# A transformer decoder step on 8 cores: the last token block of the head sums, token sums and row transposes cut from 128 columns to 8

## The chip, the cores and the metric

The kernel runs on the 8 cores of one Trainium2 chip. Every core runs the same program on its own share of the tokens, with no traffic between cores. The metric is the device time of the slowest core, in microseconds (us); the median of several runs is given.

## What is computed

The reference is one inference step of a 2-layer decoder: 2048 prompt tokens and 8 groups of 8 sample tokens, model width 1024, all in float32. Layer A is a pooling mixer with a memory cross-attention, layer B a sliding-window attention (12 query heads of 64, 4 key/value heads, window 128) with a memory cross-attention. Cut to what matters here:

```
def rms_norm(x, g):
    y = xf * lax.rsqrt(jnp.mean(xf * xf, axis=-1, keepdims=True) + EPS)
    return (y * g.astype(jnp.float32)).astype(x.dtype)

z = rms_norm(x, norm_b[j]) @ w_in_b[j]
q, gq, qm, gm = jnp.split(z, ...)
q = rope_partial(rms_norm(q.reshape(B, T, N_Q_HEADS, HEAD_DIM), q_norm[j]), pos)
k = rope_partial(rms_norm(k.reshape(B, T, N_KV_HEADS, HEAD_DIM), k_norm), pos)
```

So there is one root mean square per token over the 1024 features (the token sum), and one per token and head over the 64 features of a head (the head sum), for queries and keys of both attentions.

## The kernel before, in words

**Layout.** Everything is kept feature-major: features on the 128 partitions, tokens along the free axis. A core holds 408 token columns in layer A: 16 columns before its window, 128 of the window before its own tokens, 256 own tokens and 8 sample tokens. Keys, values and layer A's queries use 392 of them (`NKV`), layer B's queries 264 (`NQ`), the memory 256.

**Projections.** The weights come in 61 slabs of 128 output features (`P name` in the table `STEPS`). `project` (L542) does a slab as 8 chunks of 128 input features times 3 passes of split float32 (fp32r): 24 matmuls of 128x128 weights, with 256 to 408 token columns streamed. SyncE fetches a slab (512 KB) four slots ahead, ScalarE (L757) and VectorE (L935) split it in two parts.

**Sums and rows, the part that the change touches.** Sums over features must turn round the layout, so TensorE does them by blocks of tokens. In each of these functions the token block is the *stationary* operand, the one that is loaded as weights:

- `sums` (L553; `SM`, `SX`, `XS` in the table): for each block, the 128 features x 128 tokens of summed squares are the weights and a column of ones is streamed, which gives a column of 128 token sums in `ps_v`.
- `rstd_rows` (L561; `RB`): for each block, the reciprocal roots of the tokens, spread over 128 columns, are transposed, which gives rows of 128 tokens in `ps_v`. Weights are 128 tokens x 128 columns, the identity is streamed.
- `head_sums` (L570; `HS`): for each block, the squares of a head slab are the weights, and 2 columns that pick the two heads are streamed. Float32 takes two passes, so one such matmul is two loads and two matmuls of the trace. For the slabs that get a rotation, a matmul with a permutation (L574) follows.
- `head_rows` (L582; `HN`): for each block, the factors of the heads are transposed to rows in `ps_h`. A query slab has one such transpose (the rows are wanted for the sample tokens alone; the others are scaled elsewhere), a key slab one per block.

The tokens of `KVB` (0 to 392) make 4 blocks, those of `QB` (0 to 264) 3, those of `XB` (0 to 408) 5, the memory (`MB`) 2. All blocks are 128 wide: the last one starts at `NKV - P` and laps over the one before, since the sample tokens are 8 columns only. The transposes of the values (L591) already use blocks of their own, with a last one of 8 columns.

**What sets the order.** `STEPS` is a hand-written order that every engine walks through. TensorE's instructions stand in exactly this order. VectorE makes the mean (L1001), GpSimd the power -0.5 (L1233), VectorE widens the factors (L1019) and, after the transpose, multiplies (L1032 and L1029). Semaphore rings `T`, `V`, `H` guard the PSUM tensors `ps_t`, `ps_v`, `ps_h`, one user at a time. `KW n` issues n matmuls of ones (L712) while TensorE has nothing to do at the start.

Of the kernel before, what the change touches and what calls it, by code (L numbers as in the profile page):

```python
# [27 lines left out]
P = 128  # L28
# [7 lines left out]
DS = 8  # L36
# [20 lines left out]
KVB = [0, BLK, 2 * BLK, NKV - P]  # L57
QB = [at - BLK for at in KVB[1:]]
XB = [0] + [KV0 + at for at in KVB]
MB = [0, P]  # L60
# [46 lines left out]
KW 14 | P m0k0  # L107
# [121 lines left out]
def build(nc, io):  # L229
    with ExitStack() as ctx:  # L230
# [80 lines left out]
        ps_h = ctx.enter_context(nc.psum_tensor("ps_h", [P, 512], F32))  # L311

# [188 lines left out]
        def _(pe):  # L501
# [45 lines left out]
            def sums(name):  # L547

                pe.wait_ge(sums_in, SS[name])
                V.wait_free(pe, name)  # L550
                square = sum_m if name == "mem" else sum_x
                for j, at in enumerate(SS_BLOCKS[name]):
                    last = mm(ps_v[:, j:j + 1], square[:, at:at + P], ones[:, 0:1], start=True, stop=True, skip_group_check=True)  # L553
                last.then_inc(V.full[0], 1)

            def rstd_rows(name):

                pe.wait_ge(token_rstd, SS[name])
                V.wait_free(pe, name)
                for j, at in enumerate(SS_BLOCKS[name[1:]]):  # L560
                    last = tr(ps_v[:, at:at + P], rstd_t[:, SS[name] - 1, j:j + 1].to_broadcast([P, P]), ident)  # L561
                last.then_inc(V.full[0], 1)

            def head_sums(name):
# [4 lines left out]
                for j, at in enumerate(head_blocks(name)[0]):  # L569
                    last = mm(ps_t[:, 1, 2 * j:2 * j + 2], head_sq[:, slot, at:at + P], head_sel, start=True, stop=True,  # L570
                              skip_group_check=True)
# [5 lines left out]
            def head_rows(name):  # L577
# [3 lines left out]
                for j, at in enumerate([0] if name in QUERIES else head_blocks(name)[0]):  # L581
                    last = tr(ps_h[:, at:at + P], head_w[:, j * P:(j + 1) * P], ident)  # L582
# [131 lines left out]
            pe.wait_ge(consts_in, 1)  # L714
            for kind, name in STEPS:
# [212 lines left out]
        def _(dve):  # L928
# [19 lines left out]
            def variances(name):  # L948
# [3 lines left out]
                ve.tensor_scalar(rstd_t[:, i, 0:nb], ps_v[:, 0:nb], 1.0 / D, EPS, ALU.mult, ALU.add).then_inc(V.free[0], 1)  # L952
# [38 lines left out]
            def head_variance(name):  # L991
# [9 lines left out]
                mean = ve.scalar_tensor_tensor(out, by_block(ps_t[:, 1, 0:2 * nb]), scale, by_block(e).to_broadcast([P, nb, 2]),  # L1001
# [20 lines left out]
            def head_norm(name):  # L1022
# [4 lines left out]
                if name in QUERIES:  # L1027
                    rows = query_rows(name)[:, n - DS:n]
                    ve.tensor_tensor(rows, ps_h[:, P - DS:P], rows, ALU.mult).then_inc(H.free[0], 1)  # L1029
# [435 lines left out]
```

## Time and profile before

| | |
|---|---|
| median of 3 runs | 316.18 us (315.84 to 316.2) |
| the profiled execution | 316.62 us |
| its slowest core (core 5), first to last instruction | 314.8 us |
| the other cores | 311.0 to 313.7 us |
| TensorE busy, matmuls / weight loads, core 5 | 302.3 us (96%) / 279.5 us (89%) |
| VectorE, ScalarE, GpSimd busy, core 5 | 191.3, 157.4, 102.7 us |
| read from HBM | 37.65 MB |

How to read it: PE is TensorE's matmul side, PEld its weight loads, which can run beside the matmuls. All numbers are of core 5 unless a row says otherwise. 1.8 us of the profiled execution lie outside the span of its slowest core. The end of a matmul is modelled by the profiler, and its start is put down early where its weights are still being loaded; the starts of the weight loads give the better clock for TensorE, since loads and matmuls alternate strictly.

### The profile page before, as it was taken

What the parts mean: (1) busy time and instruction counts of PE and PEld (TensorE: products, weight loads), DVE (VectorE), ACT (ScalarE), POOL (GpSimd) and SP (SyncE); (2) the same over time, 40 slices, a digit from 0 to 9 for tenths busy, and PEclk for the clock granted to TensorE, in tenths of its full rate; (3) what the DMA queues carried; (4) which work ended last, traced back from release to release, by engine and by line L of the source; (5) the groups of instructions that cost most, each with busy time, mean ns of one, the idle gap of its engine ahead of it and who ended that gap; (6) DMA issues with size and microseconds to landing.
All of it is one profiled execution on the core that took longest, in us unless ns stands there. A gap on an engine that the chain in (4) does not pass through costs nothing.

```text
span 314.8 us, 5506 instructions; the slowest of 8 cores (311.0 to 314.8 us)
## 1 busy us (share of the span) xinstructions
PE 302.3 (96%) x2110; PEld 279.5 (89%) x2110; DVE 191.3 (61%) x362; ACT 157.4 (50%) x313; POOL 102.7 (33%) x101
## 2 busy tenths in 40 slices
PE   6479999999999999999999999999999999999996
PEld 6469999999889998769999999998888888897996
DVE  0576967257645678775555548746576568674561
ACT  1693883238533233433554452557646667774420
POOL 0043026422564893000221245035962552230000
PEclk9597999999999999999999999999999999999999
DMA  6998449410751242222343331444224224132391
GB/s 86 325 278 278 147 166 324 143 67 2 221 195 69 67 136 98 103 69 67 133 136 126 101 108 67 130 138 133 70 73 130 69 67 132 70 103 104 94 267 56
DMA packets 14250, 40.51 MB, mean 129 GB/s; under 512 B 2920, under 2 KB 4720, under 8 KB 14224
## 3 DMA queue, kind: packets, MB, share of 16 engines
q1 hardware_dynamic: 14224, 40.15, 40.3%
q8 instruction: 17, 0.28, 0.3%
q14 instruction: 9, 0.07, 0.1%
HBM read 37.65 MB, written 2.75 MB: 128 GB/s over the span
## 4 chain that ended last, share of the span: by engine, by line
PE 88%; ACT 3%; DMA 3%; SPq 2%; POOL 2%; issue 1%; DVE 1%; ACTq 0%; DVEq 0%; POOLq 0%
PE ps_z L542 64%; PE ps_s L631 4%; PE ps_v L678 4%; PE ps_t L648 3%; PE ps_t L570 3%; DMA raw_sb<-w 3%; PE ps_t L574 2%; SPq L455 1%; ACT split_a_sb L760 1%; PE ps_t L684 1%; PE ps_h L542 1%; PE ps_h L582 1%; ACT slabs_sb L757 1%; PE ps_s L623 1%; PE ps_s L684 1%
## 5 line engine op out<-in xcount | busy, mean ns | idle before, releaser
L542 PE MATMUL ps_z<-split_a_sb,slabs_sb 128*128 128x392 f32 (+3 forms) x744 | 127.5, 330 | 7.3 <-DVE slabs_sb L1140 5.9
L542 PEld LDWEIGHTS ps_z<-split_a_sb,slabs_sb 128*128 128x128 f32 x744 | 120.6, 193 | 10.9 <-DVE slabs_sb L1140 6.1
L542 PE MATMUL ps_z<-split_b_sb,slabs_sb 128*128 128x264 f32 (+2 forms) x672 | 97.4, 303 | 0.0
L542 PEld LDWEIGHTS ps_z<-split_b_sb,slabs_sb 128*128 128x128 f32 x672 | 93.5, 189 | 3.1 <-issue 3.0
L935 DVE TENSOR_TENSOR slabs_sb<-raw_sb,slabs_sb 128x1024 fp32r<-128x1024 f32 x59 | 78.4, 1328 | 27.9 <-ACT slabs_sb L757 27.6
L757 ACT ACTIVATE slabs_sb<-raw_sb 128x1024 fp32r<-128x1024 f32 x59 | 62.2, 1054 | 8.6 <-PE ps_z L542 6.8
L1262 POOL TENSOR_TENSOR attn_sb<-attn_sb,inv_sb 128x1024 f32<-128x1024 f32 (+2 forms) x14 | 23.6, 1689 | 41.2 <-DVE inv_sb L1074 41.2
L784 ACT ACTIVATE turned_sb<-gate_sb 128x392 f32<-128x392 f32 (+1 forms) x16 | 7.7, 481 | 28.5 <-DVE gate_sb L981 28.5
L1049 DVE TENSOR_REDUCE top_sb<-ps_s 128x4 f32<-128x1024 f32 x11 | 13.5, 1225 | 9.6 <-PE ps_s L631 9.6
L760 ACT ACTIVATE split_a_sb<-x_sb,tables_sb 128x408 fp32r<-128x408 f32 (+1 forms) x16 | 9.4, 631 | 19.0 <-DVE x_sb L1124 19.0
L857 ACT ACTIVATE attn_t_sb<-ps_t 128x1024 f32<-128x1024 f32 x11 | 11.2, 1023 | 14.7 <-PE ps_t L648 14.7
L841 ACT ACTIVATE attn_sb<-ps_s,low_sb,rq_b_sb 128x256 f32<-128x256 f32 x32 | 17.6, 561 | 1.9 <-DVE low_sb L1055 1.9
L1233 POOL TENSOR_TENSOR rq_b_sb<-rq_b_sb,power_sb 128x6 f32<-128x6 f32 x8 | 10.6, 1327 | 23.8 <-DVE rq_b_sb L1001 23.8
L1279 POOL TENSOR_TENSOR pool_area_sb<-pool_area_sb 128x423 f32<-128x423 f32 (+3 forms) x16 | 18.0, 1122 | 0.8
L1124 DVE TENSOR_TENSOR x_sb<-ps_z,x_sb 128x392 f32<-128x392 f32 (+1 forms) x15 | 7.6, 504 | 11.3 <-PE ps_z L542 11.3
L1233 POOL TENSOR_TENSOR head_r_sb<-head_r_sb,power_sb 128x4 f32<-128x4 f32 (+1 forms) x6 | 7.5, 1245 | 20.2 <-DVE head_r_sb L1001 20.2
L775 ACT ACTIVATE head_sq_sb<-ps_z 128x264 f32<-128x264 f32 (+2 forms) x16 | 6.6, 415 | 14.6 <-PE ps_z L542 14.5
L981 DVE SCALAR_TENSOR_TENSOR gate_sb<-ps_z,rstd_sb 128x392 f32<-128x392 f32 (+1 forms) x16 | 7.9, 496 | 7.7 <-PE ps_z L542 7.4
L570 PEld LDWEIGHTS ps_t<-tables_sb,head_sq_sb 128*128 128x128 f32 x96 | 12.3, 195 | 0.0
L570 PE MATMUL ps_t<-tables_sb,head_sq_sb 128*128 128x2 f32 x96 | 12.0, 241 | 0.0
L648 PE MATMUL ps_t<-tables_sb,attn_sb 128*128 128x128 f32 x88 | 11.9, 278 | 0.0
L648 PEld LDWEIGHTS ps_t<-tables_sb,attn_sb 128*128 128x128 f32 x88 | 9.6, 141 | 2.0 <-issue 1.8
(169 smaller groups left out, 327.8 us busy)
## 6 DMA issues: line engine op xcount, KB each, us to landing
raw_sb<-w SPq DMA_DIRECT2D x59, 512.0 KB, 3.4
x_sb<-x SPq DMA_DIRECT2D x2, 816.0 KB, 9.2
y<-x_sb SPq DMA_DIRECT2D x8, 132.0 KB
gate_sb<-memx SPq DMA_DIRECT2D x4, 256.0 KB, 8.4
mixw_sb<-mix SPq DMA_DIRECT2D x1, 896.0 KB, 6.5
raw_sb<-w SPq DMA_DIRECT2D x2, 256.0 KB, 9.4
km_s_sb<-mem_ks SPq DMA_DIRECT2D x1, 512.0 KB, 5.5
vm_s_sb<-mem_vs SPq DMA_DIRECT2D x1, 512.0 KB, 6.9
```

The lines of the kernel that those rows point to most:

```text
L542: last = mm(bank[:, 0:n], slabs[:, s % SPLIT_SLOTS, ws, kc, :], src[:, xs, kc, col:col + n], start=(i == 0 and ws + xs == 0), stop=(i == K ...
L570: last = mm(ps_t[:, 1, 2 * j:2 * j + 2], head_sq[:, slot, at:at + P], head_sel, start=True, stop=True, skip_group_check=True)
L631: last = mm(ps_s[:, par, c * 256:(c + 1) * 256], w["q"][ROWS[par], w["c0"] + c, cols], keys, start=w["mem"] is not None, stop=True, skip_g ...
L648: last = tr(ps_t[:, kc, e * P:(e + 1) * P], attn[:, i, e, kc * P:(kc + 1) * P], ident)
L678: last = mm(ps_v[ROWS[par], c * P:(c + 1) * P], vals, attn_t[:, i, kc, par * 2 + c, :], start=(kc == 0), stop=(kc == 1), skip_group_check= ...
L757: f(slabs[:, s % SPLIT_SLOTS, 0], raw[:, s % RAW_SLOTS], ACT.Copy).then_inc(high_in, 1)
L841: last = f(attn[:, i, e, :], ps_s[:, e // 2, (e % 2) * 256:(e % 2 + 1) * 256], ACT.Exp, bias=low[:, i, e:e + 1], scale=unit_factors(name)[ ...
L935: ve.tensor_tensor(slabs[:, s % SPLIT_SLOTS, 1], raw[:, s % RAW_SLOTS], slabs[:, s % SPLIT_SLOTS, 0].bitcast(F32), ALU.subtract).then_inc( ...
L1049: own(ve.tensor_reduce(top[:, i, :], ps_s[:, :, :].rearrange("p r (c n) -> p (r c) n", c=2), AX.X, ALU.max))
L1233: return tt(a, a, power[:, 0:a.shape[1]], ALU.pow)
L1262: tt(p_, p_, r, ALU.mult).then_inc(attn_in, 1)
L1279: own(tt(dst[:, start:UW], src[:, start:UW], src[:, start - half:UW - half], ALU.add))
```

## The change

The lists of blocks hold pairs of start and width now, and the last block of `KVB`, `QB` and `XB` is the 8 sample tokens alone. Everything that loops over blocks takes the width. The sums move to 8 columns of their own in `ps_t` and `ps_v`, since 120 of the partitions of the last column are not written any more and VectorE still reads all 128; two matmuls of ones fill these columns once at the start, and one of the 14 matmuls of `KW 14` goes. Memory slabs keep their two blocks of 128.

```
-KVB = [0, BLK, 2 * BLK, NKV - P]
-QB = [at - BLK for at in KVB[1:]]
-XB = [0] + [KV0 + at for at in KVB]
-MB = [0, P]
+KVB = [(0, P), (BLK, P), (2 * BLK, P), (NKV - DS, DS)]
+QB = [(at - BLK, n) for at, n in KVB[1:]]
+XB = [(0, P)] + [(KV0 + at, n) for at, n in KVB]
+MB = [(0, P), (P, P)]
...
-KW 14 | P m0k0
+KW 13 | P m0k0
...
+        square_sums, token_sums = ps_t[:, 1, 448:448 + 2 * len(KVB)], ps_v[:, 448:448 + 2 * len(KVB)]
...
-                for j, at in enumerate(SS_BLOCKS[name]):
-                    last = mm(ps_v[:, j:j + 1], square[:, at:at + P], ones[:, 0:1], start=True, stop=True, skip_group_check=True)
+                for j, (at, w) in enumerate(SS_BLOCKS[name]):
+                    last = mm(token_sums[0:w, j:j + 1], square[:, at:at + w], ones[:, 0:1], start=True, stop=True, skip_group_check=True)
...
-                for j, at in enumerate(SS_BLOCKS[name[1:]]):
-                    last = tr(ps_v[:, at:at + P], rstd_t[:, SS[name] - 1, j:j + 1].to_broadcast([P, P]), ident)
+                for j, (at, w) in enumerate(SS_BLOCKS[name[1:]]):
+                    last = tr(ps_v[:, at:at + w], rstd_t[0:w, SS[name] - 1, j:j + 1].to_broadcast([w, P]), ident[0:w, 0:w])
...
-                for j, at in enumerate(head_blocks(name)[0]):
-                    last = mm(ps_t[:, 1, 2 * j:2 * j + 2], head_sq[:, slot, at:at + P], head_sel, start=True, stop=True,
+                for j, (at, w) in enumerate(head_blocks(name)[0]):
+                    last = mm(square_sums[0:w, 2 * j:2 * j + 2], head_sq[:, slot, at:at + w], head_sel, start=True, stop=True,
...
-                for j, at in enumerate([0] if name in QUERIES else head_blocks(name)[0]):
-                    last = tr(ps_h[:, at:at + P], head_w[:, j * P:(j + 1) * P], ident)
+                for j, (at, w) in enumerate([(0, DS)] if name in QUERIES else head_blocks(name)[0]):
+                    last = tr(ps_h[:, at:at + w], head_w[0:w, j * P:(j + 1) * P], ident[0:w, 0:w])
...
             pe.wait_ge(consts_in, 1)
+            for spare in (square_sums, token_sums):
+                mm(spare, ones[:, :], ones[:, 0:2 * len(KVB)], start=True, stop=True, skip_group_check=True)
```

On VectorE the readers take the new places and the same shapes (`token_sums` at L952, `square_sums` at L1001, `ps_h[:, 0:DS]` at L1029).

No step changes its place in the order. What changes are the sizes of 14 blocks of sums and 14 transposes, and the two matmuls at the start. In the rows below a matmul is written as output <- inputs, then rows x columns of the output and a count. The change puts 2 lines ahead of TensorE's functions, so L553, L561, L570, L574, L582 and L542 read L555, L563, L572, L576, L584 and L544 there.

TensorE, layer A, from the token sums of x to the scores of unit A0 (`SX x`, `HS aq0`, `P au0`, `RB rx`, `HS aq1`, `P am0`, `HN aq0`, `SC A0`), before:

```order
L553 MATMUL ps_v<-ones_sb,sum_x_sb 128x1 x5
L570 MATMUL ps_t<-tables_sb,head_sq_sb 128x2 x4
L542 MATMUL ps_z<-split_a_sb,slabs_sb 128x408 x24
L561 MATMUL ps_v<-tables_sb,rstd_t_sb 128x128 x5
L570 MATMUL ps_t<-tables_sb,head_sq_sb 128x2 x4
L542 MATMUL ps_z<-split_a_sb,slabs_sb 128x392 x24
L582 MATMUL ps_h<-tables_sb,head_w_sb 128x128
L631 MATMUL ps_s<-km_sb,turned_sb 128x256 x4
```

and with the change:

```order
L555 MATMUL ps_v<-ones_sb,sum_x_sb 128x1 x4
L555 MATMUL ps_v<-ones_sb,sum_x_sb 8x1
L572 MATMUL ps_t<-tables_sb,head_sq_sb 128x2 x3
L572 MATMUL ps_t<-tables_sb,head_sq_sb 8x2
L544 MATMUL ps_z<-split_a_sb,slabs_sb 128x408 x24
L563 MATMUL ps_v<-tables_sb,rstd_t_sb 128x128 x4
L563 MATMUL ps_v<-tables_sb,rstd_t_sb 128x8
L572 MATMUL ps_t<-tables_sb,head_sq_sb 128x2 x3
L572 MATMUL ps_t<-tables_sb,head_sq_sb 8x2
L544 MATMUL ps_z<-split_a_sb,slabs_sb 128x392 x24
L584 MATMUL ps_h<-tables_sb,head_w_sb 128x8
L633 MATMUL ps_s<-km_sb,turned_sb 128x256 x4
```

Each of the first four groups of small matmuls now ends in one with 8 rows or 8 columns of output, and the single transpose ahead of the scores has 8 columns.

TensorE, the keys of layer B (`XS 0`, `HS bk0`, `P bk1`, `RB r0`, `HN bk0`, `HS bk1`), before:

```order
L553 MATMUL ps_v<-ones_sb,sum_x_sb 128x1 x4
L570 MATMUL ps_t<-tables_sb,head_sq_sb 128x2 x4
L574 MATMUL ps_t<-head_t_sb,tables_sb 128x392
L542 MATMUL ps_z<-split_a_sb,slabs_sb 128x392 x24
L561 MATMUL ps_v<-tables_sb,rstd_t_sb 128x128 x4
L582 MATMUL ps_h<-tables_sb,head_w_sb 128x128 x4
L570 MATMUL ps_t<-tables_sb,head_sq_sb 128x2 x4
L574 MATMUL ps_t<-head_t_sb,tables_sb 128x392
```

and with the change:

```order
L555 MATMUL ps_v<-ones_sb,sum_x_sb 128x1 x3
L555 MATMUL ps_v<-ones_sb,sum_x_sb 8x1
L572 MATMUL ps_t<-tables_sb,head_sq_sb 128x2 x3
L572 MATMUL ps_t<-tables_sb,head_sq_sb 8x2
L576 MATMUL ps_t<-head_t_sb,tables_sb 128x392
L544 MATMUL ps_z<-split_a_sb,slabs_sb 128x392 x24
L563 MATMUL ps_v<-tables_sb,rstd_t_sb 128x128 x3
L563 MATMUL ps_v<-tables_sb,rstd_t_sb 128x8
L584 MATMUL ps_h<-tables_sb,head_w_sb 128x128 x3
L584 MATMUL ps_h<-tables_sb,head_w_sb 128x8
L572 MATMUL ps_t<-tables_sb,head_sq_sb 128x2 x3
L572 MATMUL ps_t<-tables_sb,head_sq_sb 8x2
```

Here four groups of small matmuls stand behind each other, and each of them now ends in a narrow one.

TensorE, layer B's queries (`HS bqm1`, `HN bqm0`, `P bq1`, `HS bq0`, `HN bqm1`, `SC M0`), before:

```order
L570 MATMUL ps_t<-tables_sb,head_sq_sb 128x2 x3
L582 MATMUL ps_h<-tables_sb,head_w_sb 128x128
L542 MATMUL ps_z<-split_b_sb,slabs_sb 128x264 x24
L570 MATMUL ps_t<-tables_sb,head_sq_sb 128x2 x3
L574 MATMUL ps_t<-head_t_sb,tables_sb 128x264
L582 MATMUL ps_h<-tables_sb,head_w_sb 128x128
L631 MATMUL ps_s<-km_sb,pool_area_sb 128x256 x4
```

and with the change:

```order
L572 MATMUL ps_t<-tables_sb,head_sq_sb 128x2 x2
L572 MATMUL ps_t<-tables_sb,head_sq_sb 8x2
L584 MATMUL ps_h<-tables_sb,head_w_sb 128x8
L544 MATMUL ps_z<-split_b_sb,slabs_sb 128x264 x24
L572 MATMUL ps_t<-tables_sb,head_sq_sb 128x2 x2
L572 MATMUL ps_t<-tables_sb,head_sq_sb 8x2
L576 MATMUL ps_t<-head_t_sb,tables_sb 128x264
L584 MATMUL ps_h<-tables_sb,head_w_sb 128x8
L633 MATMUL ps_s<-km_sb,pool_area_sb 128x256 x4
```

The three blocks of the head sums become two of 128 and one of 8, and the transpose behind them is 8 wide.

## Rows read from the trace of the kernel before

**Rows 1.** Page, parts 1, 2 and 4.

```profile
PE 302.3 (96%) x2110; PEld 279.5 (89%) x2110; DVE 191.3 (61%) x362; ACT 157.4 (50%) x313; POOL 102.7 (33%) x101
...
PEclk9597999999999999999999999999999999999999
...
PE 88%; ACT 3%; DMA 3%; SPq 2%; POOL 2%; issue 1%; DVE 1%; ACTq 0%; DVEq 0%; POOLq 0%
```

**Rows 2.** Waits of PE, from 30 us on: us in total, times, longest.

```profile
PE ps_z L542 <- DVE split_a_sb L1118: 0.6, 1, 0.6
PE ps_h L582 <- DVE head_w_sb L1019: 0.2, 1, 0.2
```

**Rows 3.** Weight loads, 184.0 to 186.2 us: start, us, engine, line, columns x rows, count.

```profile
184.52 0.97 PEld L570 LDWEIGHTS ps_t<-tables_sb,head_sq_sb 128*128 128x128 f32 x8
185.41 0.30 PEld L574 LDWEIGHTS ps_t<-head_t_sb,tables_sb 128*128 128x128 f32 x2
```

**Rows 4.** Weight loads, 286.5 to 288.5 us, values of unit Ws.

```profile
286.81 0.30 PEld L664 LDWEIGHTS ps_v<-attn_t_sb,v_old_sb 128*128 128x128 f32 x2 [0.21 <-ACT attn_t_sb L855]
287.16 0.29 PEld L665 LDWEIGHTS ps_v<-attn_t_sb,v_new_sb 8*128 8x128 f32 x2
287.51 0.30 PEld L664 LDWEIGHTS ps_v<-attn_t_sb,v_old_sb 128*128 128x128 f32 x2
```

**Rows 5.** Weight loads, 100.3 to 101.3 us, transposes of unit As.

```profile
100.87 0.19 PEld L641 LDWEIGHTS ps_t<-tables_sb,attn_sb 32*128 32x128 f32 x2 [0.17 <-issue]
101.10 0.30 PEld L542 LDWEIGHTS ps_z<-split_a_sb,slabs_sb 128*128 128x128 f32 x2
```

**Rows 6.** Weight loads, 87.2 to 88.9 us, scores of unit As.

```profile
87.07 0.47 PEld L648 LDWEIGHTS ps_t<-tables_sb,attn_sb 128*128 128x128 f32 x4
87.70 0.57 PEld L607 LDWEIGHTS ps_s<-km_s_sb,qbd_m_sb 128*32 128x32 f32 x4 [0.17 <-issue]
88.68 0.30 PEld L542 LDWEIGHTS ps_z<-split_a_sb,slabs_sb 128*128 128x128 f32 x2 [0.41 <-issue]
```

**Rows 7.** Weight loads, 285.4 to 286.0 us, transposes of unit Ws.

```profile
285.67 0.14 PEld L643 LDWEIGHTS ps_t<-tables_sb,attn_sb 96*128 96x128 f32 x1 [0.17 <-issue]
285.72 0.09 PEld L644 LDWEIGHTS ps_t<-tables_sb,attn_sb 96*8 96x8 f32 x1
285.81 0.30 PEld L542 LDWEIGHTS ps_z<-split_a_sb,slabs_sb 128*128 128x128 f32 x2
```

**Rows 8.** Weight loads, 197.0 to 198.3 us, transposes of the values bv0.

```profile
197.51 0.41 PEld L591 LDWEIGHTS ps_t<-tables_sb,head_t_sb 128*128 128x128 f32 x4
197.95 0.42 PEld L542 LDWEIGHTS ps_z<-split_b_sb,slabs_sb 128*128 128x128 f32 x3
```

**Rows 9.** Weight loads, 235.2 to 235.8 us, the transpose of slab bq3.

```profile
235.13 0.19 PEld L542 LDWEIGHTS ps_z<-split_b_sb,slabs_sb 128*128 128x128 f32 x1
235.27 0.14 PEld L582 LDWEIGHTS ps_h<-tables_sb,head_w_sb 128*128 128x128 f32 x1
235.38 0.54 PEld L542 LDWEIGHTS ps_z<-split_b_sb,slabs_sb 128*128 128x128 f32 x4
```

**Rows 10.** PE, 67.2 to 68.5 us, the transpose of slab aq0 and the scores of A0.

```profile
67.55 0.27 PE L582 MATMUL ps_h<-tables_sb,head_w_sb 128*128 128x128 f32 x1
67.75 0.92 PE L631 MATMUL ps_s<-km_sb,turned_sb 64*128 64x256 f32 x6
```

**Rows 11.** PE, 0 to 20 us, core 5.

```profile
1.05 5.35 PE L712 MATMUL ps_s<-ones_sb 128*128 128x128 f32 x28 [1.05 <-DVE pool_area_sb L1132]
12.28 4.53 PE L542 MATMUL ps_z<-split_a_sb,slabs_sb 128*128 128x256 f32 x24 [5.87 <-DVE slabs_sb L1140]
```

**Rows 12.** PE, 4 to 13 us, core 2.

```profile
7.05 0.96 PE L542 MATMUL ps_z<-split_a_sb,slabs_sb 128*128 128x256 f32 x6
9.21 1.02 PE L542 MATMUL ps_z<-split_a_sb,slabs_sb 128*128 128x256 f32 x6 [1.19 <-DVE split_a_sb L939]
```

**Rows 13.** Busy time in 24 to 32 us, core 5: us, five engines, granted clock, DMA share, GB/s.

```profile
24.00:32.00 8.00, 8.00 (x57) 8.00 (x57) 5.49 (x15) 2.98 (x7) 2.86 (x3) 0.79 0.76 263
```

More of the change, by code:

```diff
@@ L951, in variances @@
                 i, nb = SS[name] - 1, len(SS_BLOCKS[name])
-                ve.tensor_scalar(rstd_t[:, i, 0:nb], ps_v[:, 0:nb], 1.0 / D, EPS, ALU.mult, ALU.add).then_inc(V.free[0], 1)
+                ve.tensor_scalar(rstd_t[:, i, 0:nb], token_sums[:, 0:nb], 1.0 / D, EPS, ALU.mult, ALU.add).then_inc(V.free[0], 1)
                 V.wait_read(dve, name)
@@ L1000, in head_variance @@
                 out, scale = (query_factors(name), 1.0) if name in QUERIES else (by_block(head_r[:, i, 0:2 * nb]), 1.0 / HD)
-                mean = ve.scalar_tensor_tensor(out, by_block(ps_t[:, 1, 0:2 * nb]), scale, by_block(e).to_broadcast([P, nb, 2]),
+                mean = ve.scalar_tensor_tensor(out, by_block(square_sums[:, 0:2 * nb]), scale, by_block(e).to_broadcast([P, nb, 2]),
                                                ALU.mult, ALU.add)
@@ L1028, in head_norm @@
                     rows = query_rows(name)[:, n - DS:n]
-                    ve.tensor_tensor(rows, ps_h[:, P - DS:P], rows, ALU.mult).then_inc(H.free[0], 1)
+                    ve.tensor_tensor(rows, ps_h[:, 0:DS], rows, ALU.mult).then_inc(H.free[0], 1)
                     return
```

## The prediction

> **What bounds the kernel now.** First the page: TensorE's matmul side is busy 96% of the span and makes up 88% of the chain that ended last; the other engines stand far behind, VectorE at 61% [rows 1]. Then its waits: from 30 us to the end TensorE waits 0.8 us in all for others [rows 2]. So whatever TensorE's own stream of instructions gains or loses after 30 us goes into the end time nearly whole, and the question is what a narrow block costs or saves in this stream. For that I read the starts of weight loads, since a load and its matmul alternate.
>
> The head sums show the price of a full block. Eight loads of 128x128 float32 start at 184.52 us and the next line's at 185.41 [rows 3]: 0.111 us for one. Only 2 columns are streamed, so the load is the whole price; the matmul hides behind it.
>
> Next I looked for shapes like the new ones, with few rows or few columns of weights.
> - Values of unit Ws: two loads with 128 rows, two with 8 rows, and so on. Each pair starts 0.35 us after the other [rows 4]. Two loads are 0.22 us and 48 streamed columns 0.04 us (128 are 0.107 us, below), so 0.09 us is left at each change between 128 and 8 rows, and the stream isn't hidden behind a load there either.
> - Transposes of unit As, weights of 32 rows: 0.23 us from the first load to the projection's [rows 5]. Two such loads are 0.11 us, 32 columns 0.03 us: 0.09 us is left again.
> - Scores of unit As, weights of 128 rows x 32 columns: a fifth load of L648 would have started at about 87.51 us (four at 0.109 us from 87.07), this one starts at 87.70, 0.20 us later: the last transpose's stream of 0.11 us, and 0.09. On its way out, 0.98 us are one load of 0.03 us, four streams of 256 columns (0.215 us each) and 0.09 [rows 6].
> - Scores of A0 with 64 rows come 0.20 us after the transpose ahead of them: 0.11 us of stream and 0.09 us [rows 10].
>
> So a change of the array's partition (full, 32 or 64 rows, 32 columns) lets the stream run out, waits 0.09 us, and then the next load lies open. This kernel pays that at both ends of each such group. The loads of transposes are cheaper: 0.05 to 0.06 us for 128 columns (285.67 to 285.72 us) [rows 7].
>
> **The change, part by part.** All prices are between starts of loads at the full clock.
>
> *Narrow sums* (12 head sums, 2 token sums, weights 128 rows x 8 columns). Before, the last load of a full block and the two loads of the last block: 3 x 0.111 = 0.335 us until the next line's load. Now: 0.11 for the full load, its stream of 1 or 2 columns (0.00 to 0.03), a pause of 0.09, the two narrow passes, a pause of 0.09. Nothing shows the two passes. A load of 32 columns is 0.03 us [rows 6], so one of 8 is at least 0.01: the passes are 0.02 us at least. If each narrow stream takes as much as the 32 columns of rows 5 (0.03), they are 0.07. The new total is 0.31 to 0.39, a difference of -0.02 to +0.055 a group. I take +0.02, between the ends and nearer to none, since streams fall in proportion from 256 through 128 and 48 to 32 columns. One group (bqm1's, whose transpose of bqm0 follows at once) is counted below; 13 x 0.02 = **+0.25 us** (-0.3 to +0.7).
>
> *Narrow transposes* (10 of queries, 2 of keys, 2 of rstd rows; weights 8 rows x 128 columns). Alone between projections, one costs 0.11 us today (loads at 235.27 and 235.38): its load is hidden behind the stream ahead, its stream behind the next load [rows 9]. Now: pause 0.09, open load 0.055, 8 columns 0.01, pause 0.09, and the next load of 0.11 open, 0.36 in all: +0.25. By what follows:
> - a full float32 load follows (slabs bq3, bq4, bq5, rows rx, key slab bk0): 5 x 0.25 = 1.25;
> - a transpose follows, whose load is 0.055 (rows r0, key slab bk1): 2 x 0.20 = 0.40;
> - scores with another partition follow, so that the exit is paid today already (0.20 us [rows 10]; then 0.09 + 0.055 + 0.01 + 0.09 = 0.25 from the same point): aq0, aq1, bqm1, bq0, bq1, 5 x 0.05 = 0.25;
> - the bfloat16 mask follows (bq2), its load at most as long as a transpose's: 0.16;
> - bqm0 comes right behind the narrow head sum and shares a pause: 0.09 for both.
>
> Together **+2.15 us**, up to +2.45 if 8 columns stream as long as 32.
>
> *Start.* Two matmuls of ones are added, one is taken away. The 28 passes took 5.35 us, 0.19 each [rows 11], so two passes more are up to 0.4 us. On core 5 they are hidden by the 5.87 us until the first slab is split [rows 11]. On core 2 the first projection begins at 7.05 us, right behind them, but it waits 1.19 us for VectorE soon after [rows 12]. Without that cover it would be +0.4 us there. I take 0.
>
> *Other engines.* VectorE's and GpSimd's instructions keep their shapes. Results of the transposes come some 0.15 us later, those of the sums at most 0.06; TensorE's waits of 0.8 us are all that stands close, and they are for GB and HX steps that themselves follow TensorE, so they move along and absorb nothing. After this, the bound is still TensorE.
>
> Sum: 2.15 + 0.25 + 0.1 (half of what the 8-column streams may add) = **+2.5 us**. Against the profiled execution: 316.62 + 2.5 = 319.1 us. It lies 0.44 us above the median of the runs; 316.18 + 2.5 = **318.7 us** is the forecast, with 318.0 to 319.1 as its own spread.
>
> The Trainium skill (TensorEngine Tiling (Array Packing), Key Properties) states that changing the tiling mode drains TensorE, and its list of configurations has none narrower than 32 rows or 32 columns. By that rule each narrow block here would bring a drain in and a drain out; the trace agrees, with 0.09 us in five places.
>
> **The rivals.**
> 1. *The floor.* Every narrow stream holds the array as long as 32 columns do. Then 13 x 0.055 + 2.45 = +3.15 us, **319.3 us**. Against it: no stream in the trace is shorter than 32 columns beside a change of partition, so nothing decides it. The same skill page (Instruction Overhead) gives about 60 cycles for any matmul, which would be 0.025 us; that is this case.
> 2. *All narrow blocks run in the full array: faster.* The transposes of values with 8 columns of weights show no pause: five loads' spacing from 197.51 to 197.95 us is even, 0.11 each [rows 8], and 285.72 to 285.81 neither [rows 7]. If that held for 8 columns of sums and 8 rows, 14 x 2 x (0.111 - 0.02) = 2.5 us of loads would go, and some 0.6 us of streams where no full load follows: -3.1 us, **313.1 us**. It decides at one point: whether the load behind an 8-wide block comes within 0.03 us or after 0.1. Against it: rows 4 has 8 rows and pays; rows 6 has float32 sums with 32 columns and pays.
> 3. *Half of it:* the sums run in the full array like rows 8, the transposes pay: -2.5 + 2.3 = -0.2, **316.0 us**. For it: the only 8-column blocks in the trace pay nothing, though they are transposes, and sums are not. Against it: rows 6.
> 4. *The start shifts.* The granted clock drops at the start on core 5, to 5 tenths, after it had nothing to do from 6.4 to 12.3 us [rows 1, 11]. A warm-up that ends 0.4 us later may spare or bring a stretch at half clock on the slowest core; between 24 and 32 us the mean granted clock was 0.79 [rows 13], which is 8 x 0.21 = 1.7 us lost. **317.0 or 320.4 us.**
>
> **How the numbers follow.** Forecast 0.62, floor 0.19, start 0.06, all in the full array 0.06, half 0.07. The first three are slower than before by over 0.2%, about what a measurement of this kernel can tell from no change: 0.87. Half gives 316.0, of which 0.04 within and 0.03 beyond 0.2%, so faster is 0.09 with the full array, same 0.04. The range for 8 in 10 runs from 317.6 (forecast's low end less 0.4 for the runs' own spread) to 319.9 (floor and the same 0.4 and a little for the start); it leaves out the full array, the half and parts of the start.
>
> **What would show it.** Loads around the narrow groups: 0.36 us instead of 0.11 for bq3's transpose, with idle time of the weight side put down to issue; 0.3 to 0.4 us over a head sum's last block instead of 0.335; the two-pass time tells forecast from floor. Spans of all cores should grow by the same 2.5 us, between 55 and 265 us only, with 292 us to the end unchanged. The prediction is wrong if the load behind an 8-wide sum or transpose comes without a pause, if TensorE's waits after 30 us grow past 1.5 us, or if the first 24 us move the slowest core by a microsecond.

## The result, and the profile after

Over 21 runs each, the changed kernel takes 317.09 us in the median (315.75 at the lowest) and the kernel before 315.65. The ratio is **1.005** with a 95% interval of 1.0035 to 1.0064: slower by 1.6 us, between 1.1 and 2.0. One of the 21 runs of the changed kernel took 336.87 us, with two cores at a granted clock of 0.89 and 0.91, and the ratio leaves it out. The direction was foreseen, the size was not: +2.5 us and 318.7 us had been forecast, with 317.6 as the low end. (21 runs of the kernel before have a median 0.53 us under that of the three shown ahead of the prediction.)

Page of the changed kernel, parts 1 and 4:

```profile
PE 304.9 (97%) x2112; PEld 279.8 (89%) x2112; DVE 191.0 (61%) x362; ACT 157.2 (50%) x313; POOL 102.8 (33%) x101
...
PE 89%; ACT 3%; DMA 2%; SPq 2%; POOL 2%; DVE 1%; issue 1%; ACTq 0%; DVEq 0%; POOLq 0%
```

The spans of its cores (us, mean granted clock):

```profile
core 0: 314.8 us, clock 0.989
...
core 2: 311.6 us, clock 0.995
...
core 7: 314.2 us, clock 0.989
die 0 (median of its cores): 313.3 us, clock 0.995
die 1 (median of its cores): 313.1 us, clock 0.994
```

And TensorE's waits from 30 us on (us in total, times, longest):

```profile
PE ps_z L544 <- DVE split_a_sb L1122: 0.6, 1, 0.6
PE ps_h L584 <- DVE head_w_sb L1023: 0.2, 1, 0.2
```

TensorE still makes up the chain, 89% against 88 [rows 1], and it waits for the same two things for the same 0.8 us [rows 2]. The longest span, 314.8 us, is that of the profile before too. A core's span says little here: within one execution it moves by 3 us from core to core, and most of that comes from the first 40 us. What the change did shows in the stretches after 40 us. There the starts of the weight loads follow the order of the program so closely that a given place takes nearly the same time on every core: within 0.01 us at most places, within 0.04 at one projection near 42 us and 0.02 at the scores of M1. A total of a few hundredths is therefore no more than this noise. So all totals "in the trace" below are made like this: for each group of weight loads of one line, the time from its first load to the next group's first load, less the same in the kernel before; the median over the eight cores; and the sum over all places after 40 us. For the changed kernel it is **+1.73 us**, in agreement with the timed +1.6.

The places themselves. Weight loads around the transpose of bq3, the counterpart of [rows 9] (start, us, engine, line, columns x rows, count):

```profile
234.31 0.32 PEld L544 LDWEIGHTS ps_z<-split_b_sb,slabs_sb 128*128 128x128 f32 x2
234.77 0.13 PEld L584 LDWEIGHTS ps_h<-tables_sb,head_w_sb 8*128 8x128 f32 x1
234.92 0.66 PEld L544 LDWEIGHTS ps_z<-split_b_sb,slabs_sb 128*128 128x128 f32 x5
```

The last projection load ahead of it starts near 234.42 (234.31 and 0.11). From there 0.35 us go by to the 8-row load at 234.77, and 0.15 to the next projection's load at 234.92. In [rows 9] these were 0.14 and 0.11. Together that is 0.25 us more, as forecast.

Now weight loads around the head sums of bk0, the counterpart of [rows 3]:

```profile
183.07 0.10 PEld L555 LDWEIGHTS ps_v<-ones_sb,sum_x_sb 128*8 128x8 f32 x2
183.19 0.86 PEld L572 LDWEIGHTS ps_t<-tables_sb,head_sq_sb 128*128 128x128 f32 x8
184.08 0.30 PEld L576 LDWEIGHTS ps_t<-head_t_sb,tables_sb 128*128 128x128 f32 x2
```

Six loads of 128 columns and two of 8 lie in the group, and from 183.19 to 184.08 it takes 0.89 us. In [rows 3], with eight full loads, it also took 0.89. The narrow sums neither save nor cost anything: what the two short loads save (0.2 us), the change of partition takes.

The narrow forms together, weight side, 30 us to the end (line, shape, count, busy us, mean ns, idle us before):

```profile
L584 PEld LDWEIGHTS ps_h<-tables_sb,head_w_sb 8*128 8x128 f32 x12 | 1.6, 133 | 2.9 <-issue 2.6
...
L572 PEld LDWEIGHTS ps_t<-tables_sb,head_sq_sb 128*8 128x8 f32 x24 | 1.2, 87 | 0.2
```

The 12 transposes with 8 rows have 2.9 us of idle time ahead of them, 2.6 of it put down to "issue": 0.24 us for each, the first sign that the narrow transposes are what the 1.7 us consist of. The 24 narrow loads of the sums have 0.2 us in all. (The two narrow transposes of the rstd rows are L563 and not in this line.)

One place was not in the prediction at all. Weight loads from the transposes of slab bk1 to those of bv1, changed kernel:

```profile
196.68 0.13 PEld L584 LDWEIGHTS ps_h<-tables_sb,head_w_sb 8*128 8x128 f32 x1 [0.17 <-issue]
196.84 0.36 PEld L593 LDWEIGHTS ps_t<-tables_sb,head_t_sb 128*128 128x128 f32 x4
197.22 2.96 PEld L544 LDWEIGHTS ps_z<-split_b_sb,slabs_sb 128*128 128x128 f32 x24
200.13 0.41 PEld L593 LDWEIGHTS ps_t<-tables_sb,head_t_sb 128*128 128x128 f32 x4
```

The same stretch of the kernel before:

```profile
197.51 0.41 PEld L591 LDWEIGHTS ps_t<-tables_sb,head_t_sb 128*128 128x128 f32 x4
197.95 3.13 PEld L542 LDWEIGHTS ps_z<-split_b_sb,slabs_sb 128*128 128x128 f32 x24
201.02 0.42 PEld L591 LDWEIGHTS ps_t<-tables_sb,head_t_sb 128*128 128x128 f32 x4
```

The 24 loads of projection bqm0 take 2.91 us from 197.22 to 200.13, and took 3.07 us from 197.95 to 201.02. Before, two gaps between loads, of 0.267 and 0.171 us, stood among gaps of 0.122, at the same instruction on all eight cores. No semaphore is named for them, so they stand in no list of waits. In the changed kernel they are gone, and the projection is 0.17 us shorter.

### The profile page after: what moved, and what is told of

Its sections match the earlier page's. It is cut to its first block, busy times and chain, and to the rows that moved or that the text cites. A ratio compares the mean times of both kernels' runs of the same rounds, so it can differ in the third digit from the quotient of the medians.

```text
span 314.8 us, 5510 instructions; the slowest of 8 cores (311.6 to 314.8 us)
## 1 busy us (share of the span) xinstructions
PE 304.9 (97%) x2112; PEld 279.8 (89%) x2112; DVE 191.0 (61%) x362; ACT 157.2 (50%) x313; POOL 102.8 (33%) x101
## 4 chain that ended last, share of the span: by engine, by line
PE 89%; ACT 3%; DMA 2%; SPq 2%; POOL 2%; DVE 1%; issue 1%; ACTq 0%; DVEq 0%; POOLq 0%
PE ps_z L544 64%; PE ps_s L633 4%; PE ps_v L680 4%; PE ps_t L650 3%; PE ps_t L572 3%; DMA raw_sb<-w 2%; PE ps_t L576 2%; ACT split_a_sb L764 1%; PE ps_h L584 1%; SPq L457 1%; PE ps_t L686 1%; PE ps_h L544 1%; ACT slabs_sb L761 1%; PE ps_s L625 1%; PE ps_s L686 1%
## 5 line engine op out<-in xcount | busy, mean ns | idle before, releaser
L544 PE MATMUL ps_z<-split_a_sb,slabs_sb 128*128 128x392 f32 (+3 forms) x744 | 127.6, 330 | 4.8 <-DVE slabs_sb L1144 3.3
L544 PEld LDWEIGHTS ps_z<-split_a_sb,slabs_sb 128*128 128x128 f32 x744 | 120.7, 193 | 8.4 <-DVE slabs_sb L1144 3.5
L544 PE MATMUL ps_z<-split_b_sb,slabs_sb 128*128 128x264 f32 (+2 forms) x672 | 97.6, 303 | 0.0
L544 PEld LDWEIGHTS ps_z<-split_b_sb,slabs_sb 128*128 128x128 f32 x672 | 93.3, 189 | 3.1 <-issue 3.0
L1308 POOL TENSOR_TENSOR sum_x_sb<-attn_sb 128x392 f32<-128x392 f32 x1 | 1.0, 1035 | 30.6 <-ACT attn_sb L794 30.6
L572 PE MATMUL ps_t<-tables_sb,head_sq_sb 128*128 128x2 f32 (+1 forms) x96 | 10.9, 222 | 0.0
```

The costliest lines, as they stand in the source:

```text
L544: last = mm(bank[:, 0:n], slabs[:, s % SPLIT_SLOTS, ws, kc, :], src[:, xs, kc, col:col + n], start=(i == 0 and ws + xs == 0), stop=(i == K ...
L572: last = mm(square_sums[0:w, 2 * j:2 * j + 2], head_sq[:, slot, at:at + w], head_sel, start=True, stop=True, skip_group_check=True)
```

## The experiments

The theory that I started from: the narrow transposes carry the cost, about 2 us; the narrow sums are even; the start does nothing. The rivals were that the sums carry a part, that the added matmuls at the start move the warm-up, and that it isn't the change of partition but something that any narrower block brings. e1 to e4 ran beside each other on one chip.

**e1_start: the start alone.** The kernel before, with the two matmuls of ones added and one taken away.

```
-KW 14 | P m0k0
+KW 13 | P m0k0
...
+            for spare in (ps_t[:, 1, 448:456], ps_v[:, 448:456]):
+                mm(spare, ones[:, :], ones[:, 0:8], start=True, stop=True, skip_group_check=True)
```

> The kernel before with the start of the change alone: two matmuls of ones added, KW 14 made KW 13. Drain theory (the cost of the change sits in the pauses around narrow blocks after 55 us): same as before, within 0.3 us. Rival, the start (the slowest core is moved by the longer warm-up): a shift of 0.5 us or more either way, which would be part of the 1.4 us measured for the change.

Measured: 315.44 us against 315.53, ratio 1.0001 (0.9972 to 1.0029); in the trace 0.00 after 40 us. The start is worth nothing that shows, and the fourth rival, which had asked for 1.7 us either way, falls.

**e2_sums: narrow sums, transposes in the full array.** The changed kernel with its last transposes on 66 rows and columns, so that they need no partition of their own; the sums stay 8 wide, and their columns in PSUM move on by 48, because rows of 66 that start at column 384 or 400 of `ps_v` would write over the token sums.

```
-        square_sums, token_sums = ps_t[:, 1, 448:448 + 2 * len(KVB)], ps_v[:, 448:448 + 2 * len(KVB)]
+        square_sums, token_sums = ps_t[:, 1, 496:496 + 2 * len(KVB)], ps_v[:, 496:496 + 2 * len(KVB)]
...
                 for j, (at, w) in enumerate(SS_BLOCKS[name[1:]]):
+                    w = max(w, 66)
...
                 for j, (at, w) in enumerate([(0, DS)] if name in QUERIES else head_blocks(name)[0]):
+                    w = max(w, 66)
```

> The change with its sums 8 columns wide, but its last transposes on 66 rows instead of 8 (rows 8 to 65 carry values that nobody reads), so that they stay in the full array. Drain theory: the narrow sums still show a pause on both sides and cost 0.00 us net (0.335 us before, 0.333 us in the trace of the change), the 14 transposes lose their pauses and stream 66 columns instead of 128, which is worth 0.05 us where scores, transposes or the mask follow (8 places): 0.4 us faster than before, 315.3 us where before is at 315.65. Rival, narrow sums carry the cost of the change: slower than before by 1 us or more. Rival, the places 448 or 496 in PSUM matter: a cost on VectorE's side.

Measured: 314.88 us, ratio 0.9974 (0.9958 to 0.999), so faster than the kernel before; -0.34 us in the trace. With the transposes' pauses gone the whole cost is gone. The gain has its own places: where scores with 64 rows follow a transpose, its stream runs out in the open, and 66 columns instead of 128 take 0.05 us less there (-0.049, -0.050, -0.050 us at aq0, aq1, bqm1). The sums of the groups that a full load follows stand at -0.01 us or less each.

**e3_w66: all last blocks 66 wide.** 66 was chosen as the first even width above 64.

```
+LAST = 66
-KVB = [(0, P), (BLK, P), (2 * BLK, P), (NKV - DS, DS)]
+KVB = [(0, P), (BLK, P), (2 * BLK, P), (NKV - LAST, LAST)]
...
-                for j, (at, w) in enumerate([(0, DS)] if name in QUERIES else head_blocks(name)[0]):
+                for j, (at, w) in enumerate([(0, LAST)] if name in QUERIES else head_blocks(name)[0]):
...
-                    ve.tensor_tensor(rows, ps_h[:, 0:DS], rows, ALU.mult).then_inc(H.free[0], 1)
+                    ve.tensor_tensor(rows, ps_h[:, LAST - DS:LAST], rows, ALU.mult).then_inc(H.free[0], 1)
```

> The change with a last block of 66 columns instead of 8, for sums and transposes alike (it laps over the block ahead). Drain theory: 66 rounds up to the full array, so no pause anywhere; a load of 66 float32 columns takes 0.06 us instead of 0.11, so 14 x 2 x 0.05 = 1.4 us saved on sums and 8 x 0.05 = 0.4 us on transposes: 1.6 to 1.8 us faster than before. Rival (narrow blocks cost in themselves, in proportion to how narrow): between before and the change, slower than before by 0 to 1 us.

Measured: **314.15 us**, ratio 0.9958 (0.9939 to 0.9978); -1.47 us in the trace, a little less than the 1.6 to 1.8 expected. Head sums of bk0 in its trace:

```profile
183.28 0.87 PEld L573 LDWEIGHTS ps_t<-tables_sb,head_sq_sb 128*128 128x128 f32 x8
184.06 0.30 PEld L577 LDWEIGHTS ps_t<-head_t_sb,tables_sb 128*128 128x128 f32 x2
```

0.78 us instead of 0.89: two loads of 66 columns save 0.10 us, and nothing pauses. The 14 groups save 0.103 us each, 1.44 us, and the streams 0.05 us at each of seven places, 0.34 us. Two things come back. The scores of M1 start to wait; TensorE of that place:

```profile
216.25 0.22 PE L585 MATMUL ps_h<-tables_sb,head_w_sb 66*128 66x66 f32 x1
216.71 1.13 PE L634 MATMUL ps_s<-km_sb,pool_area_sb 64*128 64x256 f32 x8 [0.24 <-ACT attn_sb L846]
```

Between the transpose and the scores lie 0.46 us, with 0.24 put down to ScalarE's softmax (L846): +0.15 us there. And the stall of projection bqm0 grows to 3.135 us, +0.06. (Some +0.1 us are spread over other places.) This kernel is 0.4% faster than the one before and beats both.

**e4_w64: all last blocks 64 wide.** The same edit with `LAST = 64`.

> As e3_w66, but 64 columns, two less. Drain theory: all 28 groups leave the full array again. A sum group costs 0.11 + 0.09 + 2 x 0.06 + 0.09 = 0.41 us against 0.335 before, +1.0 us for 14; the transposes stream 64 columns instead of 8 between their pauses, so 14 x 0.05 more than the 2.0 us which they cost in the change: +2.7 us. Together 3.5 us slower than before, and 5 us slower than e3_w66. Rival (cost by narrowness): within 0.3 us of e3_w66.

Measured: 319.81 us, ratio 1.0127 (1.0102 to 1.0152); +3.09 us in the trace. Two columns and rows fewer than e3, and 4.6 us more in the trace. The same group:

```profile
184.82 0.95 PEld L573 LDWEIGHTS ps_t<-tables_sb,head_sq_sb 128*128 128x128 f32 x8
185.79 0.30 PEld L577 LDWEIGHTS ps_t<-head_t_sb,tables_sb 128*128 128x128 f32 x2
```

0.97 us, where 66 columns took 0.78. And the forms of both, weight side, 30 us to the end; e3 first:

```profile
L573 PEld LDWEIGHTS ps_t<-tables_sb,head_sq_sb 128*66 128x66 f32 x24 | 2.4, 140 | 0.0
...
L585 PEld LDWEIGHTS ps_h<-tables_sb,head_w_sb 66*128 66x128 f32 x12 | 1.7, 144 | 0.2
```

then e4:

```profile
L573 PEld LDWEIGHTS ps_t<-tables_sb,head_sq_sb 128*64 128x64 f32 x24 | 2.3, 134 | 0.2
...
L585 PEld LDWEIGHTS ps_h<-tables_sb,head_w_sb 64*128 64x128 f32 x12 | 1.6, 134 | 2.9 <-issue 2.6
```

The load of a 64-wide block isn't longer (134 against 140 ns); the idle time ahead of the transposes went from 0.2 to 2.9 us, the same 2.9 as with 8 rows. So the pause is that of leaving the full array, it does not depend on how narrow the block is, and 66 does not pay it where 64 does. The Trainium skill (TensorEngine Tiling (Array Packing), Key Properties) says that switching the tiling mode drains the engine, with 64 the widest partial mode in its list; the two runs agree, at 0.2 us of idle against 2.9 for 12 transposes. e4 holds a second proof, which its expectation had left out. Behind the transposes of aq0, aq1 and bqm1 come scores whose weights have 64 rows too. Weight loads of that place (aq1, core 2), e4:

```profile
69.55 0.13 PEld L585 LDWEIGHTS ps_h<-tables_sb,head_w_sb 64*128 64x128 f32 x1 [0.25 <-issue]
69.55 0.57 PEld L634 LDWEIGHTS ps_s<-km_sb,turned_sb 64*128 64x128 f32 x6
```

and the changed kernel, with 8 rows (aq0):

```profile
66.17 0.13 PEld L584 LDWEIGHTS ps_h<-tables_sb,head_w_sb 8*128 8x128 f32 x1 [0.25 <-issue]
66.32 0.73 PEld L633 LDWEIGHTS ps_s<-km_sb,turned_sb 64*128 64x128 f32 x8
```

From a transpose with 8 rows to scores with 64 the next load waits 0.15 us; from 64 rows to 64 rows it starts at once. The three places together cost 0.1 us less than in the kernel before, while the transposes of bq3, bq4 and bq5 cost 0.29 us each. It is the change from one partition to another that is paid, and not the small block. This is also a part of why the trace has 3.1 us where 3.5 were expected. The timed difference, 4.3 us, is above the trace's; three cores ran 3.4 us at a lower clock (see e9).

**e5_rows and after_again: the transposes alone.** e5 is the kernel before, with each last transpose on 32 rows (partitions 96 to 127, of which the last 8 are the sample tokens) and all sums full. The changed kernel ran again beside it.

```
-                    last = tr(ps_v[:, at:at + P], rstd_t[:, SS[name] - 1, j:j + 1].to_broadcast([P, P]), ident)
+                    lo = 96 if name != "rmem" and j == len(SS_BLOCKS[name[1:]]) - 1 else 0
+                    last = tr(ps_v[:, at + lo:at + P], rstd_t[lo:P, SS[name] - 1, j:j + 1].to_broadcast([P - lo, P]), ident[lo:P, lo:P])
...
-                    last = tr(ps_h[:, at:at + P], head_w[:, j * P:(j + 1) * P], ident)
+                    lo = 96 if name in QUERIES or (name in BK and j == len(KVB) - 1) else 0
+                    last = tr(ps_h[:, at + lo:at + P], head_w[lo:P, j * P:(j + 1) * P], ident[lo:P, lo:P])
```

> The kernel before with narrow transposes alone: the last block of the rows takes only the last 32 tokens of its 128 (rows 96 to 127), the sums stay 128 wide, the start is untouched. Drain theory: each of the 14 transposes leaves the full array, as in the change, and streams 32 columns instead of 8: 2.0 us (what the transposes cost in the trace of the change) + 14 x 0.02 + 0.13 for bqm0, which shares no pause with a sum here, less 0.17 for a stall in slab bv1 that goes: 2.2 us slower than before in the trace, so the transposes alone carry more than all of the change's 1.7 us. Rival (the cost is split between sums and transposes): about 1 us.

> The change itself once more, beside the transposes alone on the same chip. Drain theory: 1.4 to 1.8 us slower than before, and 0.3 to 0.8 us faster than e5_rows. The sum of the differences at each place after 40 us is 1.73 us again, with the stretches at half clock on other cores of the start only.

On this chip six of the eight cores had a granted clock of 0.81 in many stretches of 3 to 15 us from 34 us on, with both kernels that were profiled on it, so that the times lie near 326 us; only cores 0 and 1 can be compared, from 40 to 296 us, where they had the full clock. Measured there: e5 +2.23 us, the changed kernel +1.76 (in its first profile +1.79 on the same cores). Timed, the ratios are 1.0078 (1.0027 to 1.013) and 1.0074 (1.0021 to 1.0127), no difference between them. e5 holds no narrow sum, and its cost is above the whole change's. The 0.44 us between the two fit three things: 14 streams of 32 columns instead of 8, some 0.02 us each; a pause of 0.09 us that bqm0's transpose shares with a narrow sum in the changed kernel alone; and the 0.05 us that its sums gain. So the transposes carry the cost, and the sums none. The stream behind the pause goes in proportion: the transpose of rx costs 0.24 us with 8 columns, 0.26 with 32 (e5) and 0.29 with 64 (e4).

**e7_near and e8_far: what removes the stall in projection bqm0.** Both are e5 with fewer narrow transposes: e7 only that of the rows r0, 7 us ahead of the stall, e8 only those of rx, aq0 and aq1, 125 us and more ahead. One execution each.

```
-                    lo = 96 if name != "rmem" and j == len(SS_BLOCKS[name[1:]]) - 1 else 0
+                    lo = 96 if name == "r0" and j == len(SS_BLOCKS[name[1:]]) - 1 else 0
...
-                    lo = 96 if name in QUERIES or (name in BK and j == len(KVB) - 1) else 0
+                    lo = 0
```

(in e8 `name == "rx"` and `lo = 96 if name in AQ else 0`).

> Only one narrow transpose: the last block of the rows r0, in front of the keys (32 tokens, rows 96 to 127), 12 us ahead of the projection bv1, which has a stall of 0.17 us in the trace of before and none in that of the change. Theory near (TensorE has run ahead of what feeds its instructions since the many short matmuls of the keys, and any pause between these and bv1 fills the gap): the stall shrinks by most of the pause of 0.25 us, to under 0.05 us. Theory far (it goes by the time since the start of layer A): the same as e8_far, as both are later by some tenths.

> Narrow transposes only in layer A: rows rx, slabs aq0 and aq1 (32 tokens each), 130 us ahead of the projection bv1; some 0.4 us later from there on. Theory near: the stall of 0.17 us in bv1 stays as it is. Theory far: it shrinks to nothing.

Measured: 315.05 and 315.11 us against 315.37, single executions that decide nothing; in the trace +0.245 and +0.417 us, and the 24 loads of bqm0 take 3.07 us in both, as before. (The transposes ahead of that projection are those of bv0; the two expectations name bv1.) So neither a pause 125 us ahead nor one 7 us ahead takes the stall away, and both theories fail as they were written: "near" had counted on the pause at r0, "far" on the delay from layer A. Of e7's total, 0.21 us lie at r0 (0.26 at the narrow transpose, 0.05 less at the group behind it) and the rest in the noise near 42 us. The 0.42 us of rx, aq0 and aq1 together are as in the changed kernel within 0.07.

**e9_w64_again: does 64 wide bring the clock down?** e4 once more, on another chip, beside e7 and e8.

> The blocks of 64 once more, one look at the granted clock. Its first profile had a stretch of 3.4 us at half clock right behind the sums of x (54 to 57 us) on 3 of 8 cores, which neither before nor the change shows. If the pauses around the sums bring that on, some cores show it again; it costs up to 1.7 us on such a core and would explain why e4_w64 was timed 4.3 us slower where its trace adds up to 3.1 us.

Measured: 319.44 us against 315.37; +3.13 us in the trace of cores 2 and 4, which had the full clock. Core 7 of it, three windows (window, busy us of PE, PEld, DVE, ACT, POOL, granted clock, DMA share, GB/s):

```profile
52.00:56.00 4.00, 4.00 (x30) 3.94 (x29) 1.44 (x6) 1.92 (x3) 0.72 (x1) 1.00 0.77 216
56.00:60.00 4.00, 4.00 (x15) 3.92 (x14) 1.02 (x1) 0.00 (x0) 2.52 (x2) 0.57 0.45 139
60.00:64.00 4.00, 4.00 (x27) 3.68 (x26) 0.81 (x4) 1.43 (x2) 0.01 (x1) 1.00 0.11 43
```

TensorE is busy throughout, and the granted clock falls to 0.57 in the middle window: most of it at the lower level, 1.2 instead of 2.4 GHz, so 15 matmuls instead of some 27. This stretch of some 3.4 us begins at 54 to 57 us, on 3 of 8 cores in e4 and on 4 of 8 here, each time within 4 us behind the token sums of x and the head sums of aq0, 18 loads of which 4 are 64 wide, with almost nothing streamed. A core in that state is 1.55 us later at the end of the projection behind these sums, and since the slowest core counts, that would account for the gap between +3.1 in the trace and +4.1 to +4.3 timed. None of the profiles of before, after, e1, e2, e3, e7, e8 and e10 has such a stretch there.

The width of 64 is not needed for it, though. On the chip of e5 and after_again the same stretch at half clock stands behind the same sums on 6 cores of e5 and on 5 of after_again. Core 3 of e5, same columns:

```profile
48.00:54.00 6.00, 6.00 (x37) 6.00 (x37) 1.71 (x5) 2.81 (x4) 1.26 (x2) 0.81 0.86 214
54.00:58.00 4.00, 4.00 (x14) 3.90 (x14) 1.22 (x2) 0.00 (x0) 2.71 (x2) 0.55 0.35 132
```

All sums of e5 are full, and on each of its six cores the stretch ends before the first narrow transpose starts. These cores had been at a clock of 0.81 before, which the others had not. So the small matmuls of this place can be followed by half clock at any width; that 64 wide makes it likelier on cores with the full clock (7 of 16, against none of 64) is seen, and why is not shown.

**e10_bk1: one pause right ahead of the stall.** The kernel before, with only the last transpose of slab bk1 on 32 rows, 0.2 us ahead of bv0's transposes.

```
-                    last = tr(ps_h[:, at:at + P], head_w[:, j * P:(j + 1) * P], ident)
+                    lo = 96 if name == "bk1" and j == len(KVB) - 1 else 0
+                    last = tr(ps_h[:, at + lo:at + P], head_w[lo:P, j * P:(j + 1) * P], ident[lo:P, lo:P])
```

> Only the last transpose of key slab bk1 narrow (32 tokens, rows 96 to 127). The stall of 0.17 us lies at 200 us in the 264 columns wide projection bqm0, not in bv1 as the expectations of e7 and e8 call it, and this transpose is the one close ahead of it: it, the transposes of bv0 and bqm0 follow each other. Theory near: its pauses, 0.25 us without the change of what follows, fill the gap and the stall goes, so the whole trace adds up to some 0.05 us instead of 0.22. Rival (the stall needs the pauses of all key groups, or goes by the total delay of 1 us at this place): it stays at 0.17 us, since one pause further ahead (e7) and three in layer A (e8) left it as it was.

Measured: 315.16 us against 315.55 in one execution. Weight loads in its trace:

```profile
196.03 0.13 PEld L584 LDWEIGHTS ps_h<-tables_sb,head_w_sb 32*128 32x128 f32 x1 [0.17 <-issue]
196.20 0.37 PEld L593 LDWEIGHTS ps_t<-tables_sb,head_t_sb 128*128 128x128 f32 x4
196.59 2.96 PEld L542 LDWEIGHTS ps_z<-split_b_sb,slabs_sb 128*128 128x128 f32 x24
199.50 0.41 PEld L593 LDWEIGHTS ps_t<-tables_sb,head_t_sb 128*128 128x128 f32 x4
```

The narrow transpose costs +0.263 and -0.048 us behind it, and the projection from 196.59 to 199.50 takes 2.907 us: the stall is gone, -0.164. In all +0.06 us. Together with the lengths of that projection in the other kernels this gives a pattern. It is 2.90 to 2.91 us in every kernel with a pause at bk1 (after, e4, e5, e10), 3.07 where everything ahead is as before (before, e1, e7, e8), and 3.12 and 3.135 in e2 and e3, where the transposes just ahead are shorter. So the stall depends on how fast the instructions right ahead of it are used up: shorter ones make it longer, a pause of 0.24 us right ahead makes it disappear. That fits instructions that arrive too late for TensorE, but no row of the trace shows their delivery, and that reading is only argued.

## Why the prediction was wrong

The pauses were right. What failed were the sizes of two terms, the statement that TensorE's waits would absorb nothing, and the base. The sum was too large by 0.8 us against the trace, and the base that it was added to by another 0.5. Term by term, in us per place and in all:

| term of the prediction | forecast | measured |
|---|---|---|
| narrow transposes, full float32 load behind (bq3, bq4, bq5, rx, bk0) | 5 x 0.25 = 1.25 | 0.25, 0.23, 0.24, 0.24, 0.195 = 1.15 |
| transpose behind (r0, bk1) | 2 x 0.20 = 0.40 | 0.23, 0.19 = 0.42 |
| scores behind (aq0, aq1, bqm1, bq0, bq1) | 5 x 0.05 = 0.25 | 0.03, 0.08, 0.04, -0.035, 0.04 = 0.16 |
| bq2 (mask behind) | 0.16 | 0.145 |
| bqm0 (with its narrow sum) | 0.09 | 0.12 |
| *narrow transposes together* | *2.15* | *2.00* |
| 13 narrow sums | +0.25 | -0.05 |
| half of what 8-column streams may add | +0.1 | 0 |
| stall in projection bqm0 | not seen, 0 | -0.17 |
| all other places | 0 | -0.05 |
| sum | +2.5 | +1.73 |

The class of a place was right even where the table shows 0.195 for bk0 and 0.23 for r0. In e7, where the transpose of r0 alone is narrow, the full transposes behind it (bk0's) take 0.05 us less. With these 0.05 us put down to r0, bk0 pays 0.245 and r0 0.18, against 0.25 and 0.20 forecast.

- **The pause of 0.09 us at each change of partition held.** Read from values, transposes of 32 rows and scores [rows 4, 5, 6, 10], it gave each of the 14 transposes within 0.09 us, and the total within 0.15. e5 shows it alone (+2.23), and e3 against e4, with the 64-row transposes ahead of 64-row scores, shows that the change of partition is the cause.
- **"I take +0.02" for a narrow sum failed.** It measured between 0 and -0.0075 us at each of the 13 places. From the group's last full load to the next line 0.333 us go by; 0.11 us of load and two pauses of 0.09 leave 0.04 us for the stream ahead, both narrow loads and their streams, where the prediction had allowed 0.02 to 0.10. The lower half of its own bounds was the right one; the value taken lay in the middle, though streams from 256 down to 32 columns had already fallen in proportion and no row pointed to a floor.
- **The floor rival falls**, and with it the allowance of 0.1 us for slow 8-column streams. It would have shown as +0.055 us at each sum. The transposes say the same: 8 columns cost 0.02 us less than 32, where a floor would have made them equal. The Trainium skill (TensorEngine Tiling (Array Packing), Instruction Overhead) gives about 60 cycles of overhead for each matmul. At 2.4 GHz that would be 0.025 us, an estimate. The two narrow matmuls of a sum start 0.03 us apart in the trace, so this figure may hold between two matmuls; what the runs exclude is that it is added to the pauses in full, since load, pauses and both passes end within 0.333 us where the rival had 0.39.
- **"They move along and absorb nothing" failed**, in two ways. TensorE's listed waits of 0.8 us did move along unchanged. But the scores of M1 had had 0.11 us of waiting that no list named. TensorE of that place, changed kernel first:

```profile
217.47 0.23 PE L584 MATMUL ps_h<-tables_sb,head_w_sb 8*128 8x8 f32 x1
217.64 0.92 PE L633 MATMUL ps_s<-km_sb,pool_area_sb 64*128 64x256 f32 x6
```

and the kernel before:

```profile
218.21 0.27 PE L582 MATMUL ps_h<-tables_sb,head_w_sb 128*128 128x128 f32 x1
218.52 0.70 PE L631 MATMUL ps_s<-km_sb,pool_area_sb 64*128 64x256 f32 x4
```

From transpose to scores 0.31 us went by, where 0.20 is what such a place needs [rows 10]. Now it is 0.17, where 0.15 is what a transpose with 8 rows needs ahead of such scores: the transpose comes later, and 0.08 of the 0.11 us of waiting, probably for ScalarE, are used up. e3 is the counter-test: there everything is earlier, and this wait grows and gets its name. The other piece is the stall of projection bqm0, 0.17 us, which e10 took away with one pause.
- **The base.** 2.5 us were added to 316.18, the median of three runs. Over 21 runs the kernel before has 315.65. The measured 317.09 lies 1.6 us under the forecast of 318.7: 0.53 of that is the base, and 1.07 the increment (2.5 against 1.44 between the medians). The low end of the range left 1.1 us for both, with 0.4 for the runs' own spread; either miss alone would have stayed inside, the increment by a few hundredths only.
- **The rivals "all in the full array" and "half" fall.** The load behind an 8-wide block comes after a pause, for sums as for transposes. The prediction's evidence for them, the 8-column transposes of the values that pay nothing [rows 7, 8], stands: so a block of 8 columns pays as a sum and does not as a float32 transpose. **The start** was rightly costed at nothing (e1).

## What to carry to other kernels

A block that drops from 128 to 64 or fewer rows or columns of weights leaves the full array of TensorE and pays 0.09 us and an open load on its way in and out, unless its neighbour has the same partition; float32 transposes with 8 columns of weights [rows 7, 8] are the exception seen here. For a transpose between full blocks the pauses are more than the smaller block saves, for a sum 8 wide about as much. So cut it to 66 instead, here -1.5 us in place of +1.7. Before a narrowing is costed, look at what stands behind it: a lone transpose between two projections pays 0.25 us, the same one ahead of a group that changes partition anyway only 0.04. And where TensorE is 97% busy, compare the lengths of equal groups (24 loads here, 24 loads there) before saying that nothing can be absorbed, since waits that the list doesn't name can give back a tenth of the cost.

## What was unexpected of the hardware

- The border lies between 64 and 66 (65 was not run): 12 transposes had 2.9 us of idle time ahead of them at 8, 32 and 64 rows, and 0.2 us at 66. A load, on the other hand, goes by its columns: 0.111 us for 128, 0.06 for 66 (two of them save 0.10), which agrees with the Trainium skill (TensorE: Matmul & The Clock Gate, LDWEIGHTS), where a load's time goes with the number of columns and not with the rows.
- Projection bqm0 stalls for 0.17 us at the same instruction on all eight cores, without a semaphore, and loses this stall when 0.24 us of pause come right ahead. What feeds it late stays open.
- With blocks 64 wide, 7 of the 16 profiled cores were granted half clock for 3.4 us behind a group of sums, while TensorE counted as busy all the time. On the cores that had the full clock before, none of the other kernels did this. On the chip with stretches at a clock of 0.81 it came with sums 8 and 128 wide as well, on 11 of the 12 cores that had been at that clock. Why 64 and not 8, which pauses as often, stays open.
